# Second token group of a hybrid encoder layer: memory keys and values loaded at other places of the weight queue, softmax probabilities, transposes and norms in another order

## What was changed

It reorders the second group's chain: s4n and s4 stand at other places among the input projections. The normalising half of VectorE's a1 becomes a step of its own, a1n, placed apart from the maxima; the scores of tile 4 (a1 4) stand ahead of the value product of tile 2 (a2 2). The load of XF moves from the block of w_in at column 1536 to the first block of w_out. Keys are loaded ahead of the first w_mq block where they stood ahead of the first w_mo block, the cached values ahead of the second w_mq block and the computed values ahead of the fourth, where both stood ahead of the second w_mo block. In the pacing loop, eight gather steps are pulled at four places instead of two, and none is placed ahead of two last residual products of group 1 (WITH_TURN).

```diff
...
         vca = lambda m: i("v", m) + [("ca", g, m)]
         oa = [("oa", 1, m) for m in range(4)]
         s += [("s1", 2)] + z[4:5] + [("s2", 2)] + z[5:6] + i("gc", 3) + [("s2b", 2), ("s3", 2)] + i("gb", 0) + [("s3b", 2), ("s1", 3)] + i("gb", 1)
-        s += [("s2", 3), ("s4n", 2)] + i("gb", 2) + [("s4", 2)] + i("gb", 3) + [("s2b", 3), ("s3", 3)] + vca(0) + [("s3b", 3), ("s1", 4)] + vca(1)
-        s += [("s2", 4), ("s4n", 3)] + vca(2) + [("s4", 3)] + vca(3) + [("keep", g, "u"), ("s2b", 4), ("s3", 4)] + oa[0:1] + [("s3b", 4)] + oa[1:2]
+        s += [("s4n", 2), ("s2", 3)] + i("gb", 2, 3) + [("s4", 2), ("s2b", 3), ("s3", 3)] + vca(0) + [("s3b", 3), ("s1", 4)] + vca(1)
+        s += [("s4n", 3), ("s2", 4)] + vca(2) + vca(3) + [("s4", 3), ("keep", g, "u"), ("s2b", 4), ("s3", 4)] + oa[0:1] + [("s3b", 4)] + oa[1:2]
         s += [("s4n", 4)] + oa[2:4]
         s += [("s4", 4)]
     if g == 0:
...
         s += [("rs", t) for t in TG[g]] + [("q", g, m) for m in range(5, 8)]
     mo = lambda q, t: [("mo", g, q, t)]
     if g == 0:
-        s += [("a1", 0)] + kv[12:14] + [("a1", 1), ("a2p", 0)] + kv[14:16] + [("a2", 0), ("a2p", 1)] + mo(0, 0) + [("a2", 1)]
+        s += [("a1", 0)] + kv[12:14] + [("a1", 1), ("a1n", 0), ("a2p", 0)] + kv[14:16] + [("a2", 0), ("a1n", 1), ("a2p", 1)] + mo(0, 0) + [("a2", 1)]
     else:
-        s += [("a1", 2), ("a1", 3), ("a2p", 2), ("a2", 2), ("a1", 4), ("a2p", 3)] + mo(0, 2) + [("a2", 3)] + mo(1, 2)
-        s += [("a2p", 4)] + mo(2, 2) + [("a2", 4)]
+        s += [("a1", 2), ("a1", 3), ("a1n", 2), ("a2p", 2), ("a1", 4), ("a2", 2), ("a1n", 3), ("a2p", 3)] + mo(0, 2) + [("a2", 3)] + mo(1, 2)
+        s += [("a1n", 4), ("a2p", 4)] + mo(2, 2) + [("a2", 4)]
     s += [("mo", g, q, t) for q in range(4) for t in TG[g] if ("mo", g, q, t) not in s]
     s = normed(s, "mo", 2, g) + [("turn", 2, t) for t in TG[g]]
     s += [("keep_x", DENSE[g])]
...
 PE_US = {"const": 1.0, "turn": 1.3, "memn": 1.6, "in": 4.2, "q": 4.2, "pq": 4.2, "z": 3.8, "o": 3.8, "oa": 2.1, "ob": 2.1, "of": 4.2, "back": 1.0, "mo": 3.8, "kv": 3.8, "s1": 1.9, "s2": 2.0,
          "s3": 1.1, "s3b": 3.1, "s4": 0.6, "a1": 7, "a2p": 1.5, "a2": 4.5, "sc": 0.9, "dta": 1.85, "dt": 1.85, "tt": 0.4, "gb": 1.2}
 DVE_US = {"turn": 1.4, "memr": 0.9, "memn": 1.5, "in": 0.3, "ca": 2.1, "cs": 1.8, "dta": 0.0, "dt": 2.5, "s1": 1.3, "s2": 0.2, "s3": 1.4, "s2b": 2.1, "s3b": 3.5, "s4n": 0.7, "s4": 0.7, "o": 0.45, "ob": 0.45, "of": 0.45, "rs": 0.35, "mo": 0.45,
-          "a1": 3.8, "norm": 0.9, "keep": 0.3, "rt": 1.9, "smd": 0.8, "tt": 0.6, "oh": 1.25, "d": 1.25, "v": 1.25, "final": 1.3}
+          "a1": 2.0, "a1n": 1.5, "norm": 0.9, "keep": 0.3, "rt": 1.9, "smd": 0.8, "tt": 0.6, "oh": 1.25, "d": 1.25, "v": 1.25, "final": 1.3}
 EARLY_STEPS = 5
-PULLED = {("a1", 2): 4, ("a1", 4): 4}
+PULLED = {("a1", 2): 2, ("a1n", 2): 2, ("a1n", 3): 3, ("a1n", 4): 1}
+WITH_TURN = [("mo", 1, 3, t) for t in (3, NP)]
 G0_SLOTS = 29
 BARE = [("in", 1, "gb", 3), ("in", 1, "v", 3)] + [("oa", 1, m) for m in range(4)]
 LONG = ("in", "z", "o", "oa", "ob", "of", "q", "mo", "pq")
...
     t_pe = t_dve = 0.0
     gone, held, late, odd = set(out), [], [], 0
     for w in work:
-        if w[0] in LONG:
+        if w[0] in LONG and w not in WITH_TURN or w == ("turn", 2, TG[1][0]):
             out += held
             t_pe += sum(PE_US["gb"] for x in held if x[0] == "gb")
             held = []
...
                 if i == BLOCK_AT[("w_pq", BW, 0)]:
                     wait_drained(sp, ("kv", 1, 3, 1))
                     sp.dma_start(o["mv"].rearrange("l b (t p) h d -> p (l b t) (h d)", p=P), V0).then_inc(outs, 16)
-                if i == BLOCK_AT[("w_in", 1536, 1)]:
+                if i == BLOCK_AT[("w_out", 0, 1)]:
                     wait_job(sp, ("xt", 0, NP, 1))
                     sp.dma_start(XF, a["x_features"]).then_inc(xf_in, 16)
                 if i == BLOCK_AT[("w_mq", 2 * BW, 1)]:
...
                     for j, dst in enumerate(("st_p_t", "st_s_t")):
                         wait_drained(sp, ("st", NP - 1 + j))
                         sp.dma_start(o[dst], HST[:, j, :]).then_inc(outs, 16)
-                if i == BLOCK_AT[("w_mo", 0, 1)]:
-                    wait_job(sp, ("ox", 7))
-                    sp.wait_ge(outs, 16 * 5)
+                if i == BLOCK_AT[("w_mq", 0, 1)]:
+                    wait_job(sp, ("yt", NP))
+                    sp.wait_ge(outs, 16 * 2)
                     sp.dma_start(KTB[:, 0], o["mk_t"]).then_inc(kb_in, 16)
                     sp.dma_start(KTB[:, 1], a["cache_kt"]).then_inc(kb_in, 16)
-                if i == BLOCK_AT[("w_mo", BW, 1)]:
+                if i == BLOCK_AT[("w_mq", BW, 1)]:
+                    sp.dma_start(VV[:, 1], a["cache_mem_v"].rearrange("l b (t p) h d -> p (l b t) (h d)", p=P)).then_inc(vv_in, 16)
+                if i == BLOCK_AT[("w_mq", 3 * BW, 1)]:
+                    wait_job(sp, ("ox", 7))
                     sp.dma_start(VV[:, 0], o["mv"].rearrange("l b (t p) h d -> p (l b t) (h d)", p=P)).then_inc(vv_in, 16)
-                    sp.dma_start(VV[:, 1], a["cache_mem_v"].rearrange("l b (t p) h d -> p (l b t) (h d)", p=P)).then_inc(vv_in, 16)
                 for g in range(2):
                     if i == BLOCK_AT[(("w_mo", "w_pq")[g], 0, g)]:
                         if g == 0:
...
                         dve.tensor_scalar(mx, mx, RS[0:n, col:col + 1], -MD ** -0.5, ALU.mult, ALU.mult).then_inc(mx_done, 1)
                     else:
                         dve.tensor_scalar(mx, mx, -MD ** -0.5, None, ALU.mult).then_inc(mx_done, 1)
+
+            def a1n(t):
+                n, o4 = rows(t), (pos(t) % 2) * MH
                 wait_drained(dve, ("s", t, 1))
                 rc = PSM[0:n, 2 * MH + o4:2 * MH + o4 + MH]
                 link(dve.reciprocal(rc, PSM[0:n, o4:o4 + MH]))
...
```

More of the change, by code:

```diff
@@ L2035, in _ @@
             does = {"sq": sq, "const": const, "state": state, "norm": norm, "turn": turn, "memr": memr, "memn": memn, "in": in_, "keep": keep, "ca": ca, "cs": cs, "dt": dt,
-                    "s1": s1, "s2": s2, "s3": s3, "s4n": s4n, "s4": s4, "o": residual("o"), "ob": ox, "of": ox, "rs": rs, "a1": a1, "mo": residual("mo"),
+                    "s1": s1, "s2": s2, "s3": s3, "s4n": s4n, "s4": s4, "o": residual("o"), "ob": ox, "of": ox, "rs": rs, "a1": a1, "a1n": a1n, "mo": residual("mo"),
                     "rt": route, "smd": soft_sum, "d": dot, "v": weighted, "s2b": s2b, "s3b": s3b, "tt": tt, "fold": fold, "oh": oh, "w": w, "close": close,
```

## What the kernel has to compute

```python
def layer(x, mk, mv, ...):
    mix, ... = token_mixer(rmsnorm(x, ln_mix_w), ...)   # y = rmsnorm(ssd * silu(z)); out = [y_a, y_b] @ w_out
    x = x + mix
    x = x + cross_attn(rmsnorm(x, ln_mem_w), mk, mv, w_mq, w_mo)
    x = x + peer(rmsnorm(x, ln_ffn_w), w_pq, sub_keys, u_tab, v_tab)

def cross_attn(xn, k, v, w_mq, w_mo):
    q = (xn @ w_mq).reshape(b, s, MEM_HEADS, MEM_HEAD_DIM)
    sc = einsum('bshd,bmhd->bhsm', q, k) * (MEM_HEAD_DIM ** -0.5)
    p = softmax(sc, axis=-1)
    o = einsum('bhsm,bmhd->bshd', p, v).reshape(b, s, D_ATT)
    return o @ w_mo
```

## Where the time went without the edit

| | |
|---|---|
| median of 3 runs | 1733.46 us (1732.15 to 1735.77) |
| profiled execution, its own time | 1731.49 us |
| its span in the trace | 1729.7 us |
| granted TensorE clock over the span | 0.983 |
| TensorE matmul busy | 1636.9 us (95%) |
| VectorE busy | 1160.0 us (67%) |
| ScalarE busy | 388.8 us (22%) |
| GpSimd busy | 712.5 us (41%) |
| bytes moved, mean rate | 553.80 MB, 320 GB/s |

### One profiled run, no edit

How to read it: one execution, slowest core, us unless ns; L and a number is a source line. 1 busy time by engine, 2 the same in 40 slices (tenths; PEclk the granted TensorE clock), 3 DMA queues, 4 the chain that set the end, 5 groups by cost and what they waited for, 6 DMA issues and landing times. The chain is left out here.

```text
span 1729.7 us, 19752 instructions
## 1 busy us (share of the span) xinstructions
PE 1636.9 (95%) x6930; PEld 1214.5 (70%) x6930; DVE 1160.0 (67%) x2583; ACT 388.8 (22%) x948; POOL 712.5 (41%) x603
## 2 busy tenths in 40 slices
PE   7999999999989688999899999999999999999987
PEld 6898888886767576878876666666666666666633
DVE  2352111889779688879958987775666666766776
ACT  1151123134313367536710002000000000000101
POOL 1000000224217288516655655655545545644542
PEclk9999999999999898999999999999999999999999
DMA  6534525887649799978999999999999999999997
GB/s 203 186 101 143 172 99 167 269 294 233 228 160 388 269 340 371 374 232 301 337 389 383 409 409 407 407 393 409 409 409 409 405 408 405 401 410 410 394 396 277
DMA packets 224482, 553.80 MB, mean 320 GB/s; under 512 B 15712, under 2 KB 112096, under 8 KB 223616
## 3 DMA queue, kind: packets, MB, share of 16 engines
q0 software_dynamic: 82944, 302.03, 45.3%
q1 hardware_dynamic: 118448, 238.87, 37.5%
q10 hardware_dynamic: 22992, 11.64, 2.3%
HBM read 535.40 MB, written 16.42 MB: 319 GB/s over the span
## 5 line engine op out<-in xcount | busy, mean ns | idle before, releaser
L873 POOL DMA_INDIRECT M<-in_u_tab,IDX x288 | 350.3, 1216 | 666.3 <-DVE PEER L1933 317.0
L880 POOL DMA_INDIRECT M<-in_v_tab,IDX x288 | 357.8, 1242 | 326.3 <-DVE X L1954 245.8
L1211 PE MATMUL PSB<-XN,M 128*128 128x256 f32 x2048 | 464.2, 381 | 9.1 <-DMA M<-in_u_blocks 4.1
L1219 PE MATMUL PSB<-M,HST 128*128 128x512 f32 x1024 | 461.7, 597 | 7.5 <-DVE HST L2016 5.5
L1211 PEld LDWEIGHTS PSB<-XN,M 128*128 128x128 f32 x2048 | 390.1, 191 | 108.2 <-issue 52.7
L1933 DVE CUSTOM_DVE_ANT_0 M<-M,XN 128x1024 f32<-128x1024 f32 x288 | 351.3, 1221 | 133.7 <-DMA M<-in_u_tab,IDX 133.2
L1954 DVE SCALAR_TENSOR_TENSOR X<-M,PEER,X 128x1024 f32<-128x1024 f32 x256 | 328.1, 1282 | 101.6 <-DMA M<-in_v_tab,IDX 98.7
L922 PE MATMUL PSB<-M 128*128 128x256 f32 (+1 forms) x1520 | 360.7, 398 | 7.7 <-DMA M<-in_w_in 3.8
L1219 PEld LDWEIGHTS PSB<-M,HST 128*128 128x128 f32 x1024 | 195.4, 191 | 211.0 <-issue 198.7
L922 PEld LDWEIGHTS PSB<-M 128*128 128x128 f32 x1520 | 291.4, 194 | 66.1 <-DMA M<-in_w_in 4.2
L1452 ACT ACTIVATE M<-PSB 128x256 f32<-128x256 f32 x128 | 48.2, 380 | 603.0 <-PE PSB L1211 596.3
(11 more groups left out here) (235 smaller groups left out, 1141.1 us busy)
## 6 DMA issues: line engine op xcount, KB each, us to landing
M<-in_u_blocks SPq DMA_DIRECT2D x128, 512.0 KB, 6.8
M<-in_v_tab SPq DMA_DIRECT2D x128, 512.0 KB, 6.8
M<-in_w_in SPq DMA_DIRECT2D x24, 1024.0 KB, 7.1
M<-in_w_pq SPq DMA_DIRECT2D x16, 1024.0 KB, 8.4
gate_spill<-M ACTq DMA_DIRECT2D x11, 1024.0 KB, 16.3
M<-gate_spill SPq DMA_DIRECT2D x16, 704.0 KB, 9.4
M<-in_w_out SPq DMA_DIRECT2D x8, 1024.0 KB, 5.3
M<-in_w_mq SPq DMA_DIRECT2D x8, 1024.0 KB, 9.1
```

The source lines that it names most:

```text
L873: pool.indirect_dma_start(out=UA[:, s % RR, :], out_offset=None, in_=utab, in_offset=bass.IndirectOffsetOnAxis(ap=IDX[:, n:n + 1], axis=0) ...
L880: pool.indirect_dma_start(out=VA[:, s % RR, :], out_offset=None, in_=vtab, in_offset=bass.IndirectOffsetOnAxis(ap=IDX[:, n:n + 1], axis=0) ...
L1211: last = pe.matmul(PSB[:, 4 + b % 2, 0:2 * P], UBLK[:, b % SR, c, :], XN[:, 1:3, c * P:(c + 1) * P], start=(c == 0), stop=(c == DC - 1))
L1219: last = pe.matmul(PSB[:, 2 * t + hf, :], WR[:, b % WRING, t * P:(t + 1) * P], VBLK[:, b % SR, hf * 512:(hf + 1) * 512], start=(b == 0), s ...
```

## Timing with the edit

Slower: a run takes 1.5% more time than it did.

The changed kernel takes 1758.58 us in the median (1751.27 to 1760.15, four runs) against 1732.81 us before: a ratio of 1.0147 with a 95% interval of 1.0118 to 1.0177. It is slower by some 25 us, where 10 us less had been forecast.

A forecast was written before the change was run, and what follows sets the result against it. The prediction took TensorE to set the pace, held up by waits for tile 2's value product and the chain's norm. Gains of 6 + 5 + 1 less 2 us gave 10 us, to 1723 us, range 1712 to 1732.

The forecast's parts named there:

- The price of the queue: Weight queue: keys and cached values enter ahead of w_mq blocks needed soon, beside the gathers; 2 us taken back.
- the way to lose: Keys delay w_mq blocks and the later residual load w_out: 15 us lost against 11 gained, about 1738 us; slower, chance 0.09.
- 2.2 + 3.6, some 6 us gained: Tile 2's value product: starts at about 578 instead of 580.20 us, with 3.64 us of sample scores already done.
- some 5 us gained: Waits for the chain's norm, 7.7 us in two places: norm ahead of a short step, one more projection before the transpose.
- 1 us for the later residual load and the freer last norm: Later load of the residual and freer last norm of the chain: together 1 us gained.
- What TensorE gains there should move the end: After the changed stretch the same work follows in the same order, so TensorE's gain should reach the kernel's end.

## Looking back

### Why the prediction was wrong

The kernel became 1.47% slower (1732.8 to 1758.6 us), where 0.6% faster had been forecast. The main cause is the new place of the loads: 2 MB of attention keys and 1 MB of cached values stand in the weight queue ahead of w_mq blocks that TensorE needs at once. From the last output projection to the first scores the kernel before took 34.3 us and the changed one 53.1. With the loads alone changed it took 49.3 us and the kernel was 0.78% slower (0.50 to 1.06); with them put back it took 34.4 us, and the changed kernel was 0.44% slower than before instead of 1.47%. In the other three runs with the new loads and a changed order the stretch was 49.5 to 52.0 us. Put back, the loads took the changed kernel from 1758.6 to 1739.8 us, more than any other single part did. The second cause is the new order of group 1's attention, with its split softmax: undone with the loads kept, it left the kernel 0.74% above before, at 1744.8 us. The intervals of the loads alone and of the order alone (0.21 to 0.67) overlap, so that the loads cost more rests on the stretches too, not on these two times.

**The price of the queue, "2 us", is the step that failed.** The prediction had seen that keys and cached values enter ahead of blocks needed soon, and took 2 us for it; it named this as the way to lose, at 15 us, and gave a loss of over 0.2% a chance of 9%. The first w_mq block took 25.0 us to land instead of 13.3, the second 29.4 instead of 11.7; TensorE stood 9.6 and 4.4 us. The granted clock over the stretch was 0.84 in the mean instead of 1.00: 0.69 and 0.58 over the products right behind the two waits, so in part at the lower of its levels of 2.4 and 1.2 GHz, and 1.00 again behind each. Such a product of 16 matmuls took 5.87 or 6.89 us instead of 4.04. Together: 18.8 us. With the keys alone moved, TensorE already waited 7.6 us for the first block. The profile before held the numbers. The first block landed there 3.4 us ahead of its use, against some 17 us that the 2 MB of keys then took from issue to landing. From 507 to 527 us the DMA engines were already busy for 0.98 of the time (347 GB/s), and from 527 to 561 us throughout, at 400 GB/s, with the expert gathers among the traffic. The spare room was earlier, from 491 to 507 us (67 GB/s), but the changed kernel's queue reached the keys only at 510.9.

The Trainium skill, page "DMA: Bandwidth & Descriptors", section "Queues, rings and completion order", says that on each DMA engine descriptors are consumed in ring order, while the engine takes turns between the queues it has work for. The trace agrees with the first half (a 1 MB block behind 2 MB of keys: 25.0 us); for the second, it shows that both queues moved data in these 25 us (4.58 MB on SyncE's, 5.44 MB of gathers), but not how the engines changed between them.

**The value product, "2.2 + 3.6, some 6 us gained".** The wait was rightly put down to the cached values, which landed as it ended, and it went. Counted from the first scores, the value product of tile 2 began at 19.4 us instead of 19.2, now with the 3.6 us of sample scores done: 3.4 us gained, not 6. Its transposes began 3.3 us later, as forecast, but the sample scores that follow them took 5.70 us instead of 3.64. And attention as a whole, from the first scores to the transposes of the last norm, took 118.3 us instead of 112.2. The prediction followed the chain to the first value product and stopped. TensorE waited three times for VectorE's normalised probabilities, 4.7 us ahead of that product, 2.1 and 8.0 us behind it; the longest was for the 32 sample rows, whose normalisation stood behind gather steps and a residual add that itself needs a TensorE product. With the attention order of before (softmax whole, sample scores and pulled gather steps at their old places) and the new loads kept, attention took 103.4 us. The two halves of the change cure one and the same wait: with the order alone changed, the product ran without a wait although the values stood at their old place; they landed 1.8 us ahead of it. Its gain could be had once, and both prices were paid.

**The norm, "some 5 us gained".** Both waits went (7.7 us to none). From the input projections to the output projection the lag, by which the changed kernel starts the same work later than the kernel before, fell from +4.1 to -2.0 us in spite of 2 us more wait for a w_in block, so this step gave its gain, some 8 us. That already counts a wait of 4.56 us instead of 1.8 for the last gated convolution. Behind that wait the output projection ran its first 12 us at a granted clock of 0.50 instead of 1.00, and took 40.8 us (488.95 to 529.76) against 35.8. About 3 us were left. The 5 us are not there in every profile: all five kernels with the new order had the same wait, and the output projection took 40.7 to 40.8 us in three of them and 36.2 to 36.3 in two.

The page "TensorE: Matmul & The Clock Gate" of the Trainium skill, section "What's actually happening", says that throttled is the default state and activity releases it. The trace agrees in part: the granted clock was 1.00 from 491 to 501 us before and 0.50 from 489 to 501 us behind the longer wait, and rose to 1.00 with TensorE busy all the while; but in the two profiles of 36.2 and 36.3 us the output projection behind the same wait was hardly longer than before.

**"1 us for the later residual load and the freer last norm".** The residual load cost nothing that shows. The 1.1 us wait for w_out went, but it was gone as well with that load at its old place. The rule that lets no gather step stand ahead of two last residual products saved 3.6 us up to the w_pq products (lag 28.0 to 24.4) and then made the stretch to the sweep 10.5 us longer; 5.8 us of that is one wait of TensorE that hangs on a store of gates. With the rule taken out that stretch was 88.6 us instead of 100.7, though the time fell by only 4 us, which is inside the intervals.

**Not priced: group 0.** The change splits the softmax of group 0 too, where it acts at about 235 us. It put group 1 back by 4.1 us. Undone alone, that lag went to 0.8 us and the time stayed the same (1757.5 us), so at the end it is not shown to count.

**"What TensorE gains there should move the end".** It did so for losses roughly: a lag of 34.9 us at the start of the sweep was 28.3 at the end. The sweep took 952.2 us against 958.7; it lay between 952 and 962 us in the eight profiles, so the 4 us of group 0 cannot be told at the end.

Left open: of the 25.0 us for the first block, 13.8 passed until the last of the keys ahead of it had landed and 11.2 behind that, but what either would be without the gathers is not known. Keys loaded one block later were not tried. The parts of the new order of attention were not taken apart.

### What to carry to other kernels

- A load that is wanted earlier pushes back whatever stands behind it in its queue. Before moving one, read the time to landing of the block behind it and the slack until its use, and charge the whole transfer at the rate that the queue gets there, not a share of it.
- Two remedies for one wait do not add. Price each alone against the row of the wait, and follow the new order to the last tile: here the smallest tile, of 32 rows, waited longest.
- A wait of TensorE can cost more than its length, as the matmuls behind it may run at a lower clock: 1.8 and 2.8 us more here behind waits of 9.6 and 4.4 us.

### What the runs showed that was not expected

Of 53.1 us for the queries after the change, 14 us are waits and 38.8 us busy, against 33.5 us busy for the same work before. So 5.2 of the 18.8 us lost there are not waiting at all, but slower matmuls. The 1 MB loads also varied widely in one queue: 25.0 and 29.4 us to landing between 514 and 555 us, 11.7 and 13.3 us in the kernel before.
